# Four-part masks, later transposed pairs, and a square root with reciprocal for the key norm

## The edit

The masks of the pairs are applied in four instructions of 512 columns, one for each chunk and kind, where two instructions of 1024 did it. A chunk's pairs now share a bank pair. The transposed pairs are multiplied later, into banks 4 and 5, after the first two masks. The eight fill blocks behind the pairs become five ahead of the transposed pairs and three behind them. The two copies between partition halves by ScalarE are gone; VectorE's mask instructions read across the halves. The first level waits for both start matrices, where it waited for one. GpSimd starts after the mask behind the transposed pairs. The key norm was a maximum by VectorE and then logarithm and exponential by ScalarE over 128x2048; it is now a square root by ScalarE as it empties the banks, and a maximum and a reciprocal by VectorE on 128x512, four times, spread over four tiles.

```diff
@@ -403,7 +403,7 @@
 
     slots = [(("tail", n), KD) for n in range(3)]
     for g in range(GROUPS):
-        slots += [(("tok", g), 3), (("pair", g), 8)]
+        slots += [(("tok", g), 3), (("pair", g), 5), (("init", g), 3)]
         for l in range(1, LEVELS + 1):
             slots += [(("x", g, l), 2), (("inv", g, l), 2)]
     for c in (NRC - 2, NRC - 1):
@@ -459,6 +459,9 @@
     def pq(s):
         return eight_pairs(4 + 2 * s)
 
+    def of_chunk(ap, cc):
+        return ap.rearrange("p (k c i) n -> p k c i n", k=2, c=2)[:, :, cc, :, :]
+
     def half(h):
         return slice(64 * h, 64 * h + 64)
 
@@ -482,7 +485,7 @@
         return ap.rearrange("p (m n) -> p m n", m=4)
 
     def mask(name):
-        return table(name, P).rearrange("p (o n) -> p o n", o=1).to_broadcast([P, 8, P])
+        return table(name, P).rearrange("p (o q n) -> p o q n", o=1, q=1).to_broadcast([P, 2, 2, P])
 
     def small_mask(name, l=0):
         at = CONST1[name] + l * RCH
@@ -557,9 +560,7 @@
 
             def product(j, lhsT, rhs):
                 if j >= 6:
-                    pe.wait_ge(sems["prep_out"], min(j - 5, 12))
-                if j >= 18:
-                    pe.wait_ge(sems["keys_out"], j - 17)
+                    pe.wait_ge(sems["prep_out"], j - 5)
                 pe.matmul(banks[2 + j % 6][:, :], lhsT, rhs, start=True, stop=True).then_inc(sems["prep_mm"], 1)
 
             def lora_product(j):
@@ -607,14 +608,14 @@
                                            start=True, stop=True)
                 return mm
 
-            def pairs(g, left, n):
-                for cc in range(2):
-                    t = slice((2 * g + cc) * RCH, (2 * g + cc + 1) * RCH)
+            def pairs(g, cc, n):
+                t = slice((2 * g + cc) * RCH, (2 * g + cc + 1) * RCH)
+                for q, left in enumerate((rate, k)):
                     for i, kind in kinds:
                         m = 2 * kind + i
                         for h in range(2):
                             both = p[half(h), m:A_TILE + m + 1:A_TILE, t]
-                            out = banks[2 * n + kind][token_half(h, m), 256 * cc + i * P:256 * cc + (i + 1) * P]
+                            out = banks[2 * n + kind][token_half(h, m), 256 * q + i * P:256 * q + (i + 1) * P]
                             mm = pe.matmul(out.rearrange("p (q n) -> p q n", q=2), left[half(h), m, t], both, start=True, stop=True)
                 mm.then_inc(sems["pair_mm"], 1)
 
@@ -624,7 +625,7 @@
                     for i, kind in kinds:
                         col, m = (2 * cc + i) * 64, 2 * kind + i
                         for h in range(2):
-                            mm = pe.matmul(banks[6 + kind][token_half(h, m), col:col + 64], lw[half(h), m, t], rate[half(h), m, t],
+                            mm = pe.matmul(banks[4 + kind][token_half(h, m), col:col + 64], lw[half(h), m, t], rate[half(h), m, t],
                                            start=True, stop=True)
                 mm.then_inc(sems["pair_mm"], 1)
 
@@ -667,7 +668,7 @@
 
                 if what == "mix":
                     pe.wait_ge(sems["s_ready"], c + 1)
-                    pe.wait_ge(sems["masked"], 3 * g + 3)
+                    pe.wait_ge(sems["masked"], 5 * g + 5)
                     if c:
                         pe.wait_ge(sems["y_out"], 2 * c)
                     for i in range(2):
@@ -731,23 +732,23 @@
                 turn(g, 2, 0, v)
                 turn(g, 2, 256, k).then_inc(sems["tok_mm"], 1)
                 if g:
-                    pe.wait_ge(sems["masked"], 3 * g)
+                    pe.wait_ge(sems["masked"], 5 * g)
                     pe.wait_ge(sems["invT_out"], LEVELS * g)
                 turn(g, 1, 0, rate).then_inc(sems["tok_mm"], 1)
                 fill(("tok", g))
                 pe.wait_ge(sems["tok_out"], 3 * g + 2)
-                pairs(g, rate, 2)
-                if g >= 2:
-                    pe.wait_ge(sems["y_out"], 4 * (g - 1))
+                pairs(g, 0, 2)
+                pe.wait_ge(sems["tok_out"], 3 * g + 3)
+                pairs(g, 1, 1)
+                fill(("pair", g))
+                pe.wait_ge(sems["masked"], 5 * g + 2)
                 transposed_pairs(g)
-                pe.wait_ge(sems["tok_out"], 3 * g + 3)
-                pairs(g, k, 1)
-                fill(("pair", g))
+                fill(("init", g))
                 for l in range(1, LEVELS + 1):
                     n = LEVELS * g + l
                     pe.wait_ge(sems["level_ready"], n)
                     if l == 1:
-                        pe.wait_ge(sems["init"], 2 * g + 1)
+                        pe.wait_ge(sems["init"], 2 * g + 2)
                     else:
                         pe.wait_ge(sems["inv_out"], (LEVELS - 1) * g + l - 1)
                     level_x(level_t[(n - 1) % 2])
@@ -756,12 +757,8 @@
                     pe.wait_ge(sems["x_out"], n)
                     if n > 1:
                         pe.wait_ge(sems["invT_out"], n - 1)
-                    if l == 1:
-                        pe.wait_ge(sems["init"], 2 * g + 2)
                     if l < LEVELS:
                         level_inv(s)
-                    if l == 1:
-                        pe.wait_ge(sems["masked"], 3 * g + 3)
                     level_inv_t(s)
                     recur(sequel(g, l, 1))
                     fill(("inv", g, l))
@@ -799,8 +796,10 @@
                     done = act.activation(lw[:, m, :], bank, ACT.Sigmoid, bias=col("w0", m))
                 elif j < 8:
                     done = act.activation(rate[:, m, :], bank, ACT.Sigmoid, bias=col("a0", m))
+                elif j < 12:
+                    done = act.copy(gate[:, m, :], bank)
                 else:
-                    done = act.copy(gate[:, m, :], bank)
+                    done = act.activation(bonus[:, m, :], bank, ACT.Sqrt)
                 done.then_inc(sems["prep_out"], 1)
 
             for s in range(RW_TILES):
@@ -831,11 +830,10 @@
                 if s == 7:
                     for m in range(4):
                         act.mul(kk[:, m, :], k[:, m, :], col("k_k", m)).then_inc(sems["scaled_keys"], 1)
+                if s == 9:
+                    for j in range(12, 16):
+                        product(j)
                 if s == 10:
-                    act.wait_ge(sems["keys_out"], 4)
-                    own(act.activation(bonus[:, :, :], bonus[:, :, :], ACT.Ln))
-                    own.settle()
-                    act.activation(bonus[:, :, :], bonus[:, :, :], ACT.Exp, scale=-0.5).then_inc(sems["keys_rooted"], 1)
                     act.wait_ge(sems["exponents"], 1)
                     act.activation(lw, lw, ACT.Exp, scale=-DECAY_RATE).then_inc(sems["before_exp"], 1)
                     act.activation(core.tiny[:, 96:128], core.tiny[:, 96:128], ACT.Exp, scale=-DECAY_RATE).then_inc(sems["grown"], 1)
@@ -871,13 +869,8 @@
                     turned = both_banks((2, 2, 1)[i], (0, 256, 0)[i], 256)
                     act.wait_ge(sems["tok_mm"], 2 * g + (1, 1, 2)[i])
                     act.copy(tok[:, g % 2, i, :].rearrange("p (k f) -> p k f", k=2), turned).then_inc(sems["tok_out"], 1)
-                steps(("tok", g))
-                act.wait_ge(sems["masked"], 3 * g + 1)
-                if g >= 2:
-                    act.wait_ge(sems["u_mm"], 2 * g - 2)
-                for h in range(2):
-                    act.copy(inv_t[g % 2][half(h), 4:8, :], neg_nt(g % 2)[half(1 - h), 4:8, :]).then_inc(sems["crossed"], 1)
-                steps(("pair", g))
+                for name in ("tok", "pair", "init"):
+                    steps((name, g))
                 for l in range(1, LEVELS + 1):
                     act.wait_ge(sems["x_mm"], LEVELS * g + l)
                     act.copy(xs.rearrange("p (k i) n -> p k i n", k=2), in_pairs(both_banks(2, 0, 256), 64)).then_inc(sems["x_out"], 1)
@@ -893,7 +886,7 @@
         @block.gpsimd
         def _(pool):
             for g in range(GROUPS):
-                pool.wait_ge(sems["masked"], 3 * g + 1)
+                pool.wait_ge(sems["masked"], 5 * g + 5)
                 for l in range(1, LEVELS + 1):
                     n = LEVELS * g + l - 1
                     if n >= 2:
@@ -953,10 +946,12 @@
                     own.settle()
                     own(dve.tensor_tensor(lw, decay[:, :, :], lw, ALU.subtract))
                     own.tell(sems["exponents"])
-                if s == 9:
-                    for m in range(4):
-                        dve.wait_ge(sems["prep_mm"], 13 + m)
-                        dve.tensor_scalar(bonus[:, m, :], banks[2 + m][:, :], 1e-24, None, ALU.max).then_inc(sems["keys_out"], 1)
+                if 9 <= s < 13:
+                    m = s - 9
+                    dve.wait_ge(sems["prep_out"], 13 + m)
+                    own(dve.tensor_scalar(bonus[:, m, :], bonus[:, m, :], 1e-12, None, ALU.max))
+                    own.settle()
+                    own(dve.reciprocal(bonus[:, m, :], bonus[:, m, :]))
```

(31 more changed lines are left out.)

## What the kernel has to compute

```python
def rwkv7_scan(r, w, k, v, kk, a):
    def step(state, inp):
        r_t, w_t, k_t, v_t, kk_t, a_t = inp
        sa = jnp.einsum('bhvk,bhk->bhv', state, -kk_t)
        state = (state * w_t[:, :, None, :]
                 + sa[..., None] * (kk_t * a_t)[:, :, None, :]
                 + v_t[..., None] * k_t[:, :, None, :])
        y = jnp.einsum('bhvk,bhk->bhv', state, r_t)
        return state, y

# in rwkv7_branch
kk = (k * k_k).astype(jnp.float32)
k = k * (1.0 + (a - 1.0) * k_a)
kk = kk / jnp.maximum(jnp.sqrt(jnp.sum(kk * kk, axis=-1, keepdims=True)), 1e-12)
y = rwkv7_scan(r, decay, k, v, kk, a)
```

## Baseline

| what | value |
|---|---|
| time, median of 3 runs | 3579.31 us |
| profiled execution: its own time / its span | 3571.13 / 3569.0 us |
| busy of the span: PE, DVE, ACT, POOL | 95%, 53%, 40%, 2% |
| layer 1, preparation of keys, 84 to 141 us | PE idle 3.46 us in 96 to 106, 2.45 us in 106 to 120, 1.96 us in 120 to 141 |
| granted TensorE clock there | 1.00, but 0.76 in 106 to 120 us |
| layer 1, the four groups, 141 to 290 us | PE busy 147.9 of 149 us, granted clock 1.00 |
| longest PE waits, 70 to 290 us | 5.9 us for the mixing of an input tile (DVE, L928), 2.0 us for `ready` (DVE, L998) |
| ACT, 93.4 to 105.5 us | two table loads of 1.28 us, five activations of 128x2048 at 1.9 us each and one small one |

### One profiled run, no edit

How to read it: one execution, slowest core, us unless ns; L and a number is a source line. 1 busy time by engine, 2 the same in 40 slices (tenths; PEclk the granted TensorE clock), 3 DMA queues, 4 the chain that set the end, 5 groups by cost and what they waited for, 6 DMA issues and landing times. The chain is left out here.

```text
span 3569.0 us, 53848 instructions
## 1 busy us (share of the span) xinstructions
PE 3389.1 (95%) x21888; PEld 2643.7 (74%) x21888; DVE 1884.2 (53%) x3243; ACT 1425.2 (40%) x2331; POOL 58.4 (2%) x44
## 2 busy tenths in 40 slices
PE   8998899999999998999999999899999999899898
PEld 6776678788877775787888878666677787566686
DVE  6544444577556444435775362257545531476555
ACT  5322333444244223423443233455543342555532
POOL 0010000000000110000000000000000000000000
PEclk9999999999999999999999999999999999899999
DMA  4223143222332213332233252122143342032342
GB/s 153 84 74 136 40 149 104 85 97 96 110 124 79 82 45 139 130 106 83 96 98 109 95 172 91 57 71 80 39 164 120 122 140 82 34 98 63 115 143 70
DMA packets 105380, 354.88 MB, mean 99 GB/s; under 512 B 12416, under 2 KB 12800, under 8 KB 102336
## 3 DMA queue, kind: packets, MB, share of 16 engines
q1 hardware_dynamic: 105152, 351.70, 29.2%
HBM read 306.96 MB, written 38.80 MB: 97 GB/s over the span
## 5 line engine op out<-in xcount | busy, mean ns | idle before, releaser
L225 PE MATMUL banks<-h_high,weights_high 128*128 128x512 f32 x2464 | 1001.3, 406 | 52.1 <-DVE weights_low L218 16.2
L226 PE MATMUL banks<-h_low,weights_high 128*128 128x512 f32 x2464 | 976.5, 396 | 0.0
L227 PE MATMUL banks<-h_high,weights_low 128*128 128x512 f32 x2464 | 975.6, 396 | 0.0
L225 PEld LDWEIGHTS banks<-h_high,weights_high 128*128 128x128 f32 x2464 | 470.7, 191 | 169.4 <-DVE weights_low L218 32.7
L227 PEld LDWEIGHTS banks<-h_high,weights_low 128*128 128x128 f32 x2464 | 470.6, 191 | 103.8
L226 PEld LDWEIGHTS banks<-h_low,weights_high 128*128 128x128 f32 x2464 | 471.5, 191 | 98.5 <-issue 3.3
L218 DVE TENSOR_TENSOR weights_low<-ring,weights_high 128x1024 fp32r<-128x1024 f32 x140 | 174.5, 1246 | 330.7 <-ACT weights_high L213 329.6
L1595 ACT CAST weights_high<-ring 128x1024 fp32r<-128x1024 f32 (+1 forms) x128 | 144.5, 1132 | 493.1 <-PE banks L227 468.2
L1641 DVE TENSOR_TENSOR weights_low<-ring,weights_high 128x1024 fp32r<-128x1024 f32 (+1 forms) x128 | 169.2, 1324 | 309.5 <-ACT weights_high L1595 309.5
L213 ACT CAST weights_high<-ring 128x1024 fp32r<-128x1024 f32 x140 | 146.5, 1046 | 398.2 <-PE banks L227 392.3
L1768 ACT CAST weights_high<-ring 128x1024 fp32r<-128x1024 f32 (+1 forms) x116 | 132.6, 1143 | 337.6 <-PE banks L227 337.6
(11 more groups left out here) (444 smaller groups left out, 5064.1 us busy)
## 6 DMA issues: line engine op xcount, KB each, us to landing
ring<-in_in SPq DMA_DIRECT2D x136, 512.0 KB, 3.8
ring<-in_up SPq DMA_DIRECT2D x88, 512.0 KB, 3.3
x<-in_gates SPq DMA_DIRECT2D x64, 512.0 KB, 4.1
ring<-in_gates SPq DMA_DIRECT2D x64, 512.0 KB, 3.4
ring<-in_down SPq DMA_DIRECT2D x32, 704.0 KB, 4.2
ring<-in_out SPq DMA_DIRECT2D x32, 512.0 KB, 3.3
ring<-in_branch SPq DMA_DIRECT2D x16, 768.0 KB, 4.4
stored<-g_spill SPq DMA_DIRECT2D x16, 768.0 KB, 4.6
```

The costliest lines, as they stand in the source:

```text
L225: pe.matmul(bank, core.wh[:, half, w], high, start=start, stop=False)
L226: pe.matmul(bank, core.wh[:, half, w], low, start=False, stop=False)
L227: return pe.matmul(bank, core.wl[:, half, w], high, start=False, stop=stop)
```

## Timing with the edit

Run time went up by 1.2%.

| | before | after |
|---|---|---|
| time, median of 4 runs | 3583.02 us | 3621.03 us |
| range of the runs | 3571.13 to 3586.88 | 3616.01 to 3624.97 |
| ratio after / before, 95% interval | | 1.0118 (1.01 to 1.0136) |
| span of the profiled execution | 3569.0 us | 3622.0 us |
| busy PE, DVE, ACT, POOL | 95, 53, 40, 2% | 94, 53, 39, 2% |

The kernel got slower by 1.2%, some 42 us by the ratio (36 to 49 by its interval). The profiled execution of before was the fastest of its runs, so the difference of the two spans, 53 us, is too large for the change. One point of layer 1 behind the changed phase serves better: the first copy to `gate_staging` starts at 357.50 us before and at 380.31 us after, 22.8 us later.

What follows compares the result with a forecast made beforehand. TensorE was taken as the bound in the four groups of each layer, busy 147.9 of 149 us. Predicted: 3579 + 26 (groups) + 7 (key preparation) = 3612 us, range 3592 to 3624; slower 0.83.

Steps and rivals of the forecast that it cites:

- The waits of the groups: In each layer's four groups: some 3 us of the start chain uncovered, 0.3 us for a switch; eight groups, plus 26 us.
- GpSimd beside VectorE: In the start chain: GpSimd's level masks slow a 256-column mask to 1.51 us, an addition to 1.29; chain 5.0 to 5.2.
- The clock behind the new waits: Behind the groups' waits for the second start matrix: no clock fall was priced there.
- The key norm, forecast at plus 7 us: Key preparation: ScalarE loses 3.8 us, VectorE gains 12.4 in its idle stretch, `ready` comes about when it did; about plus 7.
- the clock behind the longer wait for it: Behind the wait for `ready`, in the first group: the clock may fall, plus 0 to 4 us for each layer.
- The 7 us of waiting that were forecast there: Key preparation: TensorE finishes its blocks sooner and waits some 7 us for `ready`, against 2.0 us before.

## Review

### Why the prediction had the right cause and too small a sum

**The cause.** The change moved the transposed pairs behind five of the eight blocks of projection that used to cover the making of a group's start matrices. From the transposed pairs to the second start matrix VectorE needs 5.3 us (151.36 to 156.67 in the first group), three blocks cover about 2, and TensorE, the engine that bounds these groups, waits 3.25 us in each of eight groups, 26 us in all. Behind seven of the eight waits its clock fell as well, from 2.4 to 1.2 GHz for a few microseconds, about 14 us more. The change without its new key norm took 3622.57 us, 40 us above 3580.89; with all eight blocks put behind the transposed pairs, one line changed, it took 3591.29 us, and the four waits of a layer fell from 13.0 to 0.3 us. That is the main cause, and it is shown.

**The waits of the groups, forecast at about 3 us each: right.** The chain was added up from rows of before, with GpSimd running beside it, at 5.0 to 5.2 us; it took 5.3. The parts fell otherwise than forecast: not one mask and one addition were slowed, as before, but two masks of 256 columns, and both additions took 0.69 us.

**GpSimd beside VectorE: right, and the runs show it.** Before, a mask of 256 columns took 1.51 us beside GpSimd and an addition of 512 took 1.29 instead of 0.69. The forecast let this follow the chain to its new place. It did: the two masks of 64x256 took 2.80 us. With GpSimd started one mask earlier they took 0.87 us, the wait fell to 1.32 us in the first group, and the kernel to 3601.87 us. The Trainium skill, "GPSIMD Engine Reference", section "1. Specifications", says that GpSimd shares its SBUF interfaces with VectorE, with contention where a VectorE instruction runs in a two-port mode or has two SBUF inputs. The two masks agree: both their inputs lie in SBUF, and they went from 0.42 to 1.39 us; and a mask that reads a bank, which ran 0.5 us beside GpSimd in the kernel before, took 0.68 us there too. But not every such instruction was slowed: the mask of 128x256 just ahead of the two, also with both inputs in SBUF, took 0.43 us, though by the rows GpSimd started 0.05 us after it and ran beside it from there.

**The clock behind the new waits: left out, the step that failed.** The forecast knew that the clock had fallen to 0.76 behind an old wait of 5.9 us and priced a fall behind the wait for `ready`, but took the waits of 3.25 us for plain idle time. In layer 1 the clock was 0.83 in the ten microseconds around three of the four, and 1.00 there before: 5.1 us. In layer 2 it was 0.83 behind three and 0.66 behind one: 8.5 us. With the 26.0 us of waits that makes 39.6 us. Where the waits were 1.4 us on average (GpSimd started earlier) the clock was 1.00 behind all eight, and of the 13.1 us that layer 1 gained, only 7.5 were waiting time. So the groups cost 40 us, not 26. In the Trainium skill, "TensorE: Matmul & The Clock Gate", section "HAM oscillation — how this bites in real kernels", waits for data let the clock of 2.4 GHz drop to 1.2 for the work behind them, so that a wait is paid for more than once. The rows here agree: fill matmuls 0.43 us apart behind a wait of 3.26 us, and 0.23 apart in the kernel before.

**The key norm, forecast at plus 7 us: too large.** The kernel before with the new key norm alone took 3581.43 us against 3580.89, no difference (1.8 us less to 4.7 us more). Most of the reasoning held: the four reciprocals of 3.35 us used up VectorE's idle time (it idled 11.75 us in one piece while ScalarE ran its long activations; with the change its longest gap there is 2.30 us), the wait for mixing shrank from 5.9 to 0.9 us, and the signal that the operands are ready came within 0.5 us of before, as VectorE, busy without a gap ahead of it, sets it. What was too dear was the clock behind the longer wait for it: 1.7 us in each layer with the key norm alone, not up to 4; and of the 0 to 4 us for each layer that were forecast, the sum took 7 us, near the top. The 7 us of waiting that were forecast there were 6.0 and 4.3 in the two layers with the full change and 4.3 with the key norm alone. A wait of 2.9 us ahead of it, for products of VectorE that the reciprocals put off, took part of the time; the forecast didn't have it.

**The sum.** Forecast 26 + 7 = 33 us, measured 40 + 1, or 42 for the whole. The median, 3621.03 us, lies at the top of the range of 3592 to 3624; the ratio applied to 3583.02 gives 3625 us, one above it. The waiting of the groups was about right, the falls of the clock behind it, about 14 us, were missing, and an error of 6 us the other way in the key norm hid a part of that. That the median still lies inside the range is owed to this second error.

**What stays open.** That the 3.25 us waits make the clock fall rests on the stretches beside each other with long and with short waits: it fell behind seven of eight such waits with the full change, behind seven of eight with its old key norm, behind none of eight of 1.3 to 1.5 us, and behind one of 1.69 us where all blocks stood behind the transposed pairs. The second group of layer 1 waited 3.3 us too, between 195 and 205 us, with a granted clock of 1.00 there and in the ten microseconds behind; with the old key norm the same group, with the same wait, had 0.67. What decides between falling and not falling wasn't tried. About 2 of the 22.8 us of layer 1 and 1.5 of the 24.7 us of layer 2 have no row; TensorE's extra changes between projection and small products may be in them.

### What to carry to other kernels

When filler work covers a dependent chain, what counts is the filler between the instruction that starts the chain and the one that needs its end; moving the start behind most of the filler undoes the cover though the amount of filler is unchanged. Add up the chain with the durations that it will have where it will run, with another engine beside it. Price a new wait on a bound TensorE by the clock behind it as well: here 26 us of waits in the two layers cost about 40.

### What the runs showed of the hardware

- Two elementwise instructions of GpSimd beside VectorE took 2.93 us instead of 2.53, and VectorE's two masks 2.80 instead of 0.87: VectorE bore the greater part of this collision, 1.9 us against 0.4.
- An instruction of VectorE that reads one half of the partitions and writes the other (64x256) took 0.42 us, as 128x256 within the halves did in the kernel before, 0.41 us.
- Behind a TensorE wait of 3.26 us the granted clock fell in 14 of 16 cases, by 1.7 or 3.4 us of lost time; which of the waits went without changed from one execution to the other.
- A reciprocal of 128x512 took 3.35 us, eight times the maximum of the same shape beside it (0.42 us); four of them in each layer changed the time by nothing measurable (1.8 us less to 4.7 us more), as VectorE was idle there.
